# Reordering the prompt-head work inside the attention loop of a two-layer decoder step

**Profiler page.** One profiled execution on the slowest core, in us unless ns is written; L12 is line 12 of the kernel. 1 busy time (PEld: TensorE's weight loads), 2 busy tenths in 40 slices (PEclk: granted clock), 3 DMA queues, 4 the chain that ended last, 5 costly groups with the idle time before them and its releaser, 6 DMA issues.

```text
span 1347.8 us, 36783 instructions
## 1 busy us (share of the span) xinstructions
PE 1259.8 (93%) x15468; PEld 980.8 (73%) x15468; DVE 353.2 (26%) x1152; ACT 269.0 (20%) x714; POOL 145.8 (11%) x270
## 2 busy tenths in 40 slices
PE   7999999999999998998787778899999999999998
PEld 5887886777777776575344446688897887987966
DVE  2211112110111122003786683421221221211321
ACT  1000003000000021134876671210010010010020
POOL 3112211100000000222233340000000000000000
PEclk9999999999999999998797999999999999999999
DMA  9778788984450614454575777697988979879710
GB/s 320 298 274 308 255 339 204 310 298 165 170 180 0 248 56 156 145 105 129 162 225 166 237 238 251 254 347 289 379 306 310 389 293 346 340 297 390 283 61 31
DMA packets 107736, 322.11 MB, mean 239 GB/s; under 512 B 15432, under 2 KB 33673, under 8 KB 106420
## 3 DMA queue, kind: packets, MB, share of 16 engines
q1 hardware_dynamic: 90868, 263.71, 53.4%
q0 software_dynamic: 15552, 55.74, 14.0%
q10 hardware_dynamic: 1152, 0.30, 0.1%
HBM read 312.44 MB, written 14.52 MB: 243 GB/s over the span
## 4 chain that ended last, share of the span: by engine, by line
PE 87%; DVE 7%; issue 3%; ACT 2%; DMA 1%; POOLq 0%; POOL 0%; ACTq 0%; DVEq 0%
PE bank L1674 21%; PE bank L2178 18%; PE bank L1775 13%; PE bank L2189 9%; PE bank L1785 6%; PE bank L1730 5%; PE bank L2159 3%; PE bank L2146 2%; PE bank L1832 2%; PE bank L1797 1%; PE bank L1683 1%; PE bank L1956 1%; PE pbank L1887 1%; PE bank L1917 1%; PE bank L1962 1%
## 5 line engine op out<-in xcount | busy, mean ns | idle before, releaser
L2178 PE MATMUL bank<-X,gring 128*64 128x96 f32 x5632 | 236.8, 246 | 5.4 <-issue 5.2
L2178 PEld LDWEIGHTS bank<-X,gring 128*64 128x64 f32 x5632 | 233.6, 137 | 10.0 <-issue 9.9
L1674 PE MATMUL bank<-aT,gring 128*128 128x288 f32 x896 | 224.7, 409 | 3.5 <-DVE aT L1148 3.5
L1674 PEld LDWEIGHTS bank<-aT,gring 128*128 128x128 f32 x896 | 170.4, 191 | 51.8 <-issue 4.7
L1775 PE MATMUL bank<-aT,gring 128*128 128x288 f32 x704 | 171.0, 406 | 0.0
L1775 PEld LDWEIGHTS bank<-aT,gring 128*128 128x128 f32 x704 | 133.7, 190 | 36.9
L1187 DVE TENSOR_TENSOR hT<-hT,bank 128x288 f32<-128x288 f32 x96 | 39.3, 451 | 306.6 <-PE bank L2146 154.5
L2189 PE MATMUL bank<-Q,X 128*32 128x256 f32 x1728 | 96.9, 379 | 0.0
L1785 PE MATMUL bank<-Q 128*128 128x288 f32 x352 | 85.7, 406 | 0.0
L2189 PEld LDWEIGHTS bank<-Q,X 128*32 128x32 f32 x1728 | 58.7, 110 | 33.6 <-issue 0.2
L1785 PEld LDWEIGHTS bank<-Q 128*128 128x128 f32 x352 | 66.9, 190 | 18.5
(11 more groups left out here) (300 smaller groups left out, 1173.0 us busy)
## 6 DMA issues: line engine op xcount, KB each, us to landing
gring<-in_moe SPq DMA_DIRECT2D x176, 512.0 KB, 5.9
Q<-in_moe SPq DMA_DIRECT2D x72, 512.0 KB, 6.7
gring<-in_dense_gu SPq DMA_DIRECT2D x44, 512.0 KB, 10.3
Q<-in_cache_cmp POOLq DMA_DIRECT2D x64, 256.0 KB, 5.7
Q<-in_cache_cmp SPq DMA_DIRECT2D x64, 256.0 KB, 5.6
gring<-in_conv_in SPq DMA_DIRECT2D x24, 512.0 KB, 10.1
Q<-in_dense_down SPq DMA_DIRECT2D x16, 704.0 KB, 4.6
gring<-in_ple_gate SPq DMA_DIRECT2D x16, 512.0 KB, 6.5
```

Source lines behind the costliest of these rows:

```text
L1674: ins = pe.matmul(bank(label, k)[:, 0:T], tile[:, 128 * i:128 * i + 128], rhs[:, i, :], start=i == 0, stop=i == C - 1)
L2178: ins = pe.matmul(bank(*part(i, M_GU + f))[64 * w:64 * w + 64, CAP * u:CAP * u + CAP], gslot(("m", 0), 2 * f + u)[:, o:o + 64], ae[:, c, : ...
```

**Starting point.**

- time, median of 3 runs (lowest to highest): 1349.56 us (1348.58 to 1354.37)
- profiled execution: own time, span in the trace: 1349.56 us, 1347.8 us
- busy share of the span: TensorE, VectorE, ScalarE, GpSimd: 93%, 26%, 20%, 11%
- chain that ended last: TensorE, VectorE, issue, ScalarE: 87%, 7%, 3%, 2%
- attention loop and its tail, in the span: from 630.9 to 827.0 us
- starts of the four iterations and of the tail: 635.6, 674.9, 721.7, 769.9 and 812.0 us
- first gate product of the first embedding step: starts at 480.36 us, no idle time ahead of it

**Computes.**

```python
def nsa_sample(a, pool_cmp, pool_sel, buf_win, page_table, w_in, w_cmp, q_gain, k_gain, w_out, rel_bias):
    ...
    o_c, imp = cmp_branch(q, compress(rows_c, w_cmp), q_pos, rel_bias, k_gain[0])
    ...
    o_s = sel_branch_sample(q, kv_s, pool_sel, page_table, imp_sel, past_len, rel_bias, k_gain[1])
    o_w, new_buf = win_branch_sample(q, kv_w, buf_win, past_len, rel_bias, k_gain[2])
    y = nsa_merge(gates, o_c, o_s, o_w, w_out)

def nsa_prompt(a, w_in, w_cmp, q_gain, k_gain, w_out, rel_bias):
    ...
    o_c, imp = cmp_branch(q, compress(kv_c, w_cmp), jnp.arange(s), rel_bias, k_gain[0])
    o_s = sel_branch_prompt(q, kv_s, imp_sel, rel_bias, k_gain[1])
    o_w = win_branch_prompt(q, kv_w, rel_bias, k_gain[2])
    y = nsa_merge(gates, o_c, o_s, o_w, w_out)

def ple_add(h, p_i, gain, w_proj, w_gate):
    g = jax.nn.sigmoid(rmsnorm(h, gain) @ w_gate)
    return h + g * (p_i @ w_proj)
```

**Patch.** It reorders the instruction streams of ScalarE, VectorE and TensorE inside the attention loop, and with them one pair in the order of the banks, and sets LEAD from 2 to 3. The prompt logits, scores and exponentials of a step come later against the selected keys; the scaling of step 2p moves behind the fourth selected tile, and its transposes to the iteration's end. What each instruction computes is the same.

```diff
--- before.py
+++ after.py
@@ -67,7 +67,7 @@
 
 
 L0, L1, T0, T1 = range(4)
-LEAD = 2
+LEAD = 3
 PER = 2 * FC + C
 HALF = 4096
 HALF_AT = [0, HALF, 11136]
@@ -141,7 +141,7 @@
         last, more = p - 1, p < 3
         o += [("sq", p, 0), ("sss", p, 0)] + ([("pw", last)] if p else [])
         o += [("sq", p, 1), ("sss", p, 1)] + ([("pv", last, 0), ("pv", last, 1)] if p else []) + [("pt", p, 0), ("pt", p, 1)]
-        o += [("sq", p, 2), ("sss", p, 2)] + ([("po", 2 * p - 1), ("pv", last, 2)] if p else [])
+        o += [("sq", p, 2), ("sss", p, 2)] + ([("pv", last, 2), ("po", 2 * p - 1)] if p else [])
         o += [("sc", p + 1), ("sn", p + 1)] if more else []
         o += [("sq", p, 3), ("sss", p, 3)] + ([("pv", last, 3)] if p else [])
         o += [("wq", p + 1), ("wss", p + 1), ("imp", p + 1)] if more else []
@@ -1029,23 +1029,22 @@
             window_exps(0)
             for p in range(4):
                 key_scale(p, 1)
+                key_squares(p, 4)
+                key_squares(p, 5)
                 if p:
                     prompt_exps(2 * p - 1, 1)
-                key_squares(p, 4)
-                key_squares(p, 5)
-                prompt_exps(2 * p, 0)
 
                 key_scale(p, 2)
                 key_squares(p, 6)
                 key_squares(p, 7)
                 transposed(p, 0)
                 transposed(p, 1)
-                prompt_exps(2 * p, 1)
+                prompt_exps(2 * p, 0)
 
                 key_scale(p, 3)
                 key_squares(p, 8)
                 key_squares(p, 9)
-                prompt_exps(2 * p + 1, 0)
+                prompt_exps(2 * p, 1)
 
                 if p < 3:
                     compressed_exps(p + 1)
@@ -1065,6 +1064,7 @@
                     key_squares(p + 1, 3)
                 for i in (6, 2, 3, 4, 5):
                     transposed(p, i)
+                prompt_exps(2 * p + 1, 0)
             prompt_exps(7, 1)
 
             norm_squares(4)
@@ -1476,49 +1476,50 @@
             blocks_chosen(0)
             for p in range(4):
                 if p:
-                    prompt_out(2 * p - 2)
-                prompt_scores(2 * p, 0)
-                if p:
                     selected_factor(p - 1)
-                prompt_scores(2 * p, 1)
                 selected_scores(p, 0)
                 if p:
                     window_values(p - 1)
+                prompt_scores(2 * p, 0)
+                if p:
                     prompt_scale(2 * p - 1)
 
-                    prompt_transposed(2 * p - 1, 0)
                 selected_scores(p, 1)
+                prompt_scores(2 * p, 1)
                 if p:
                     selected_values(p - 1, 0)
                     selected_values(p - 1, 1)
+                    prompt_transposed(2 * p - 1, 0)
+                window_factor(p)
+
+                if p:
                     prompt_transposed(2 * p - 1, 1)
-                window_factor(p)
-
-                prompt_scores(2 * p + 1, 0)
-                prompt_scale(2 * p)
-                prompt_scores(2 * p + 1, 1)
                 selected_scores(p, 2)
                 if p:
+                    selected_values(p - 1, 2)
                     prompt_out(2 * p - 1)
-                    selected_values(p - 1, 2)
                 if p < 3:
                     compressed_scores(p + 1)
 
+                prompt_scores(2 * p + 1, 0)
                 selected_scores(p, 3)
                 soft(1, mxt[:, 3:4], smax_ready)
-                prompt_transposed(2 * p, 0)
                 if p:
                     selected_values(p - 1, 3)
                 if p < 3:
                     compressed_probabilities(p + 1)
-
+                prompt_scores(2 * p + 1, 1)
+                prompt_scale(2 * p)
+
+                if p < 3:
                     window_scores(p + 1)
-                prompt_transposed(2 * p, 1)
+                prompt_transposed(2 * p, 0)
                 if p < 3:
                     blocks_chosen(p + 1)
+                prompt_transposed(2 * p, 1)
                 if p:
                     sample_out(p - 1)
-            prompt_out(6)
+                prompt_out(2 * p)
             selected_factor(3)
             window_values(3)
             prompt_scale(7)
@@ -2044,43 +2045,47 @@
             window_keys(0)
             importance(0)
             for p in range(4):
+                selected_keys(p, 0)
+                if p:
+                    window_values(p - 1)
                 prompt_logits(2 * p, 0)
-                selected_keys(p, 0)
+
+                selected_keys(p, 1)
                 prompt_logits(2 * p, 1)
                 if p:
-                    window_values(p - 1)
-
-                selected_keys(p, 1)
-                if p:
-                    prompt_transposes(2 * p - 1, 0)
                     selected_values(p - 1, 0)
                     selected_values(p - 1, 1)
-                    prompt_transposes(2 * p - 1, 1)
+                    prompt_transposes(2 * p - 1, 0)
                 transposes(p, 0)
                 transposes(p, 1)
 
-                prompt_logits(2 * p + 1, 0)
+                if p:
+                    prompt_transposes(2 * p - 1, 1)
                 selected_keys(p, 2)
-                prompt_logits(2 * p + 1, 1)
                 if p:
+                    selected_values(p - 1, 2)
                     prompt_values(2 * p - 1)
-                    selected_values(p - 1, 2)
                 if p < 3:
                     compressed_logits(p + 1)
 
+                prompt_logits(2 * p + 1, 0)
                 selected_keys(p, 3)
-                prompt_transposes(2 * p, 0)
                 if p:
                     selected_values(p - 1, 3)
+                prompt_logits(2 * p + 1, 1)
                 if p < 3:
                     window_keys(p + 1)
                     importance(p + 1)
 
-                prompt_transposes(2 * p, 1)
+                prompt_transposes(2 * p, 0)
                 if p:
                     values_transposed(p - 1)
-                for i in (6, 2, 3, 4, 5):
-                    transposes(p, i)
+                transposes(p, 6)
+                transposes(p, 2)
+                transposes(p, 3)
+                prompt_transposes(2 * p, 1)
+                transposes(p, 4)
+                transposes(p, 5)
                 prompt_values(2 * p)
             window_values(3)
             prompt_transposes(7, 0)
```

**Forecast.** The prediction took a chain of hand-overs between engines in the attention stage, with no engine full, as the bound. Its terms summed as 3.5 + 2.4 - 1 = 4.9 us saved, giving 1344.5 us, 8 in 10 between 1333 and 1355.

**After the run.** Change in run time: +1.2%.

| | before | after |
|---|---|---|
| median of five runs (lowest to highest), us | 1350.31 (1348.58 to 1354.37) | 1367.16 (1364.19 to 1369.54) |
| ratio, 95% interval | | 1.0116 [1.0089, 1.0143] |
| span of the profiled execution, us | 1347.8 | 1365.3 |

The kernel became 16.9 us slower; 1344.5 us had been forecast, and 1367.16 lies above the range. The two traces, cut at the same instructions (from the start of the first projection of an embedding step, of the attention's first compressed product, of the output projection), show where. Each cell is the difference of two start times.

A forecast was written before the change was run, and what follows sets the result against it.

The forecast's parts named there:

- one more lead projection moves work without removing any, and the gate products after it start without a wait: 0: Embedding steps: setting LEAD from 2 to 3 was taken to neither gain nor cost time, 0 us.
- the change acts only inside the attention stage: Whole kernel: only the attention stage, 196 us of the span, was expected to be affected.
- -3.5 for the first iteration: Attention, first iteration: less prompt work between key tiles removes 3.5 us of the wait of up to 3.9 for key squares.
- -1.2 for each of the next two: Middle two attention iterations: two VectorE waits give back 4.7 us, less 2.5 idle and 1 overrun; net 1.2 each.
- +1 for the last: Last attention iteration: no window work to hide the late scaling, about 1 us lost.
- VectorE's wait for the prompt output: Attention: was to stay at 3.98 us, still waiting for the bank that the sample output frees last.
- The strongest way to the other side: Attention: TensorE stalls 4 us before previous head's transposes in three iterations, clock drops; 12 us lost, about 1357; slower 0.19.

**Why the prediction was wrong.**

The kernel went from 1350.3 to 1367.2 us, ratio 1.0116 [1.0089, 1.0143], where 1344.5 us had been forecast. The main cause is the change of LEAD from 2 to 3, to which the prediction gave no cost. LEAD is the number of projections that TensorE runs ahead of the gate products in the two embedding steps; each step has eight columns, with a projection and a gate product for each, and VectorE multiplies the gate product's sigmoid by the projection and adds the result to the hidden state. Setting LEAD to 3 alone in the kernel before makes it slower by a ratio of 1.0149 [1.0122, 1.0177]; the reordering with LEAD left at 2 gives 0.9985 [0.9966, 1.0004].

**The step that failed: "one more lead projection moves work without removing any, and the gate products after it start without a wait: 0".** With it failed the sentence that the change acts only inside the attention stage: each embedding step, which is outside, became 8.1 us longer. That no work was added is right. The rest rested on the start of the embedding step, where the first gate product did begin without idle time at 480.36 us, and left out the banks further on. Projections and gate products share six PSUM banks in the order in which they are issued. With pp for a projection and pg for a gate product, numbered by column, that order is with LEAD 2 pp0 pp1 pg0 pp2 pg1 pp3 pg2 pp4 pg3 pp5 pg4 ...; six places before pp5 stands pp2, whose column's gate product pg2 is followed by pp4 and pg3 before pp5 comes: a whole column, 4.85 us, for the elementwise work. With LEAD 3 it is pp0 pp1 pp2 pg0 pp3 pg1 pp4 pg2 pp5 ...; six places before pp5 again stands pp2, but pp5 now comes directly after pg2. pp2's bank is given back only after the sigmoid of pg2 (0.41 us), the product (0.46) and the addition (0.46), so TensorE stands idle for 1.57 us. This happens to pp5, pp6, pp7 and, by the same count, pg6; pg2, which has one projection between, waits 0.60 us: 6.9 us idle in each embedding step, 8.1 us with the 0.24 us that each stop costs besides. Two steps make 16.2 us, against 16.9 measured; that the two agree so closely is in part luck, since between the traces the attention is 3.6 us shorter and the rest of the span 5.0 us longer.

That it is the bank, and not the earlier projection, was shown with LEAD 3 in the kernel before, TensorE's order kept, and the gate products in two other banks: the first step took 40.90 us, against 48.98 in the changed kernel, and the kernel went to the time of before, 0.9994 [0.9981, 1.0007]. The addition that gives the bank back reads no PSUM; the bank's last reader is the product, which starts 0.49 us earlier. Giving the bank back there would take an estimated 0.49 us off each stop; no run tried it.

The trace before held what was needed: the gate product's length (3.88 us from start to start), the 0.41, 0.46 and 0.46 us of the column's elementwise work, and no idle time between them. The Trainium skill, "Perfetto Trace Analysis", section "Matmuls", says that independent groups should rotate through different PSUM banks so that emptying one overlaps the products of the next; here the rotation was there with six banks both times, and what was lost was the distance: the trace shows full overlap at LEAD 2 and 1.57 us exposed at LEAD 3. The Trainium skill, same page, section "Optimization Strategy", reads the same gap repeating on the engine that should be saturated as a possible sign of too little PSUM or SBUF for the next tile; four gaps of 1.57 us in a row are that picture, and two more banks removed them, as did LEAD 2 with the same six.

**The attention: shorter in the traces, as forecast, but too little in the measured times to be told from nothing.** Forecast was -4.9 us, as -3.5 for the first iteration, -1.2 for each of the next two, +1 for the last. The traces show -1.2, -1.7, -1.8, +0.9 and +0.1 for the tail, together -3.6. The term that failed is the first: the wait for key squares was taken to lose 3.5 of its 3.9 us, but it kept 1.8, and what was won there and ahead of the prompt logits (3.0 us of waits before, 1.3 after) came back at the iteration's end, where TensorE now waits 2.7 us for VectorE's scaling and 0.9 and 1.3 us for its copies of the transposes. Its idle time in that iteration was 8.65 us before and 8.68 after; the 1.2 us came out of its busy time (35.27 to 34.09 us), with the granted clock at 0.80 before and 0.85 after. In the third iteration VectorE's wait for the prompt output, which was to stay at 3.98 us, fell to 2.20, so the -1.8 came only in part for the reasons that the forecast gave. Timed without the change of LEAD, the reordering gives -2.0 us with an interval of -4.6 to +0.5. Set against the kernel with LEAD alone at 3 (ratio 1.0149), the whole change (1.0116) points to some 4 us for the order, but those two intervals overlap. In traces the new order took 192.6 and 192.3 us, the old one 196.2, 199.3 and 193.5: the old order alone spreads over 5.8 us, with no change to the attention. TensorE's idle time in it is no smaller than before (window less busy: 196.19 - 156.15 = 40.0, 45.3 and 45.7 in the old order, 43.2 and 43.6 in the new): the waits changed their place. How much of those few microseconds is the order, and how much the clock granted to TensorE (0.87, 0.89 and 0.92 in the old order, 0.88 in both of the new), stays open.

**The strongest way to the other side, named ahead: TensorE stalls at the previous head's transposes, 12 us lost.** The stall came, almost as described: 3.48 us three times. The loss did not: the same stalls are in the kernel with the reordering alone, which is not slower, and the granted clock over the attention did not drop (0.87 before, 0.88 after). Other waits of TensorE fell instead: for key squares from 8.0 to 2.5 us, of prompt logits for copied transposes from 5.6 to none, for the sample output from 6.6 to 3.0. The time did end on the named side, but for another reason, and beyond the 1357 us named there.

**What to carry to other kernels.**

Where results go round a fixed number of banks in issue order, a constant that sets how far one kind runs ahead also sets which result each one overwrites. Before changing it, write out the order for the old and the new value, go back by the number of banks from each entry, and ask what has to happen between that entry's last reader and now; here that is one line of arithmetic and 16 us. A stage that runs without a gap before a change is no evidence that it can give up its slack.

And a wait that grows on a busy engine is not yet a loss: the waits at the prompt transposes grew from 5.4 to 26.4 us and cost nothing that could be measured, since others went, while 13.7 us of waits in a stage that had none came out in full and with 2.5 us on top (16.2 - 13.7).

**What the runs showed of the hardware beyond that.**

A stop of TensorE cost more than its idle time: five stops with 6.9 us of idle time made the step 8.1 us longer. Without a stop, a group of 16 matmuls that is 4.04 us long is followed after 3.88 us; a stop loses these 0.16 us, and the group after it is 0.08 us longer. The granted clock was 1.00, the 2.4 GHz level, in both embedding steps before and after, so the stops of 1.57 us did not lower it there.
